# Reordered loads, blocks and chunk steps in a two-layer hybrid kernel; the last two experts' results added by one-hot products

## What was changed

At the start the parameters and tokens are loaded behind two weight loads instead of three, and the third modulation chunk is worked before the first norm's transposes; seven of these go into banks of their own. Between the layers the last two modulation chunks are worked within the combine. In the mLSTM the results come in two parts with banks of their own (heads 0, 2, 4, then the rest), and the state products of a step stand ahead of the last head of its numerators. In layer 1, experts 14 and 15 no longer scatter their results: one-hot matrices weighted by the gates, made before the experts start, place them by TensorE, while the other experts' results are read back and added before. The table in DRAM is filled first with finite values, and the output is stored in four halves.

```diff
+            if ready == "comb_done" and t in (1, 2):
+                act_mod(COMB_MODS[1 + t])
         act_rstd(len(tiles))
+
+    def ht_bank(l, which, k):
+
+        return k % (7 if (l, which) == (0, 0) else 4)
+
+    def act_first_sums():
+        for n, t in enumerate(ALL):
+            if n == 3:
+                act_mod(2)
+            act.wait_ge(S("tokens_in"), 16 * len(TOKENS))
+            act.activation(htok[:, t, :], xres[:, t, :], ACT.Square, accum_out=stat[:, n:n + 1]).then_inc(S("sum_ready"), 1)
+        act_rstd(NT)
...
+    def pe_first_norm():
+        pe.wait_ge(*pe_more("xn_ready", NT))
+
+        pe.wait_ge(S("cols_ready"), 2)
+        for k in range(7):
+            pe_norm_block(ALL, k, k)
+
+    def pe_first_norm_end():
+        pe.wait_ge(*pe_more("ht_act"))
+        pe_norm_block(ALL, 7, 0)
+        pe.wait_ge(*pe_more("ht_act", 3))
+        pe.wait_ge(*pe_more("ht_dve", 4))
...
+        def state_products(i):
+            st, d = SSD_ITER[i]
+            t = tile_of(st, d)
+            pe.wait_ge(*pe_more("ktil_ready"))
+            if i >= 2:
+
+                pe.wait_ge(S("sstate_done"), i if i == 5 else i - 1)
+            for b in range(4):
+                for lo in range(2):
+                    mm = pe.matmul(sprod(i, b)[64 * lo:64 * lo + 64], ktil[:, P * b + 64 * lo:P * b + 64 * lo + 64],
+                                   vaug[:, t, 2 * b + lo, :], start=True, stop=True)
+            mm.then_inc(S("sprod_full"), 1)
...
+        for i in range(4):
+            keep_busy(3)
+            state_products(i)
+        decays(1)
+        for n in range(4):
+            i = 4 + n
+            st, d = SSD_ITER[i]
             t = tile_of(st, d)
-            if st >= 2:
-                n = i - 4
-                if n == 0:
-                    decays(1)
-                keep_busy()
-                pe.wait_ge(S("qe_ready"), n + 1)
-                pe.wait_ge(S("sstate_done"), n_state)
-                if n:
-                    pe.wait_ge(S("num_done"), n)
-                for h in (0, 2, 4, 6, 1, 3, 5, 7):
-                    if h in (0, 4):
-                        keep_busy()
-                        pe.wait_ge(*pe_more("wts_ready"))
-                    a = 64 * (h % 2)
-                    b, j = 2 * (h % 2) + h // 6, h // 2 % 3
-                    o = psum[:, b, VA * j:VA * j + VA]
-                    pe.matmul(o, wto[n % 2][h // 4][:, h % 4, :], vaug[:, t, h, :], start=True, stop=False)
-                    mm = pe.matmul(o, qe[n % 2][a:a + 64, h // 2, :], state[d][a:a + 64, h // 2, :], start=False, stop=True)
-                mm.then_inc(S("num_full"), 1)
-                if n < 2:
-                    decays(n + 2)
-            if st < 3:
-                keep_busy()
-                pe.wait_ge(*pe_more("ktil_ready"))
-                if st == 2:
-                    pe.wait_ge(S("num_done"), d + 1)
-                elif i >= 2:
-                    pe.wait_ge(S("sstate_done"), i - 1)
-                for b in range(4):
-                    for lo in range(2):
-                        mm = pe.matmul(sprod(i, b)[64 * lo:64 * lo + 64], ktil[:, P * b + 64 * lo:P * b + 64 * lo + 64],
-                                       vaug[:, t, 2 * b + lo, :], start=True, stop=True)
-                mm.then_inc(S("sprod_full"), 1)
-                n_state += 1
-
-    NUM_BANKS = [(0, slice(0, 5, 2)), (1, slice(6, 7, 2)), (2, slice(1, 6, 2)), (3, slice(7, 8, 2))]
+            if n >= 2:
+                pe.wait_ge(S("sstate_done"), 6)
+                keep_busy(7)
+            pe.wait_ge(S("qe_ready"), n + 1)
+
+            pe.wait_ge(S("sstate_done"), max(i - 1, 4))
+            for h in NUM_ORDER:
+                if h in (0, 4):
+                    pe.wait_ge(*pe_more("wts_ready"))
+                if n and h in (0, 1):
+                    pe.wait_ge(S("num_done"), 2 * n - 1 + h)
+                if h == 6:
+
+                    pe.wait_ge(S("sstate_done"), min(i, 6))
+                    if st < 3:
+                        state_products(i)
+                a = 64 * (h % 2)
+                b, j = num_place(h)
+                o = psum[:, b, VA * j:VA * j + VA]
+                pe.matmul(o, wto[n % 2][h // 4][:, h % 4, :], vaug[:, t, h, :], start=True, stop=False)
+                mm = pe.matmul(o, qe[n % 2][a:a + 64, h // 2, :], state[d][a:a + 64, h // 2, :], start=False, stop=True)
+                if h in (4, 6):
+                    mm.then_inc(S("num_full"), 1)
+            if n < 2:
+                decays(n + 2)
+
+
+    NUM_PARTS = [[(0, slice(0, 5, 2), 0)], [(2, slice(1, 6, 2), 3), (3, slice(7, 8), 6), (1, slice(6, 7), 7)]]
...
+        def results(n, part):
+            st, d = SSD_ITER[4 + n]
+            t = tile_of(st, d)
+            parts = NUM_PARTS[part]
+            ds = slice(0, 3) if part == 0 else slice(3, 8)
+            dve.wait_ge(S("num_full"), 2 * n + part + 1)
+
+            def nheads(h):
+                return len(range(*h.indices(H)))
+
+            def of_bank(bk, h):
+                return bank(bk, nheads(h) * VA).rearrange("p (h n) -> p h n", h=nheads(h))
+
+            for bk, h, at in parts:
+                dve_step(dve.tensor_copy(den[:, 0, at:at + nheads(h)], of_bank(bk, h)[:, :, DV]))
+            dve_step(dve.tensor_scalar(den[:, 1, ds], den[:, 0, ds], -1.0, None, ALU.mult))
+            dve_step(dve.tensor_tensor(den[:, 0, ds], den[:, 0, ds], den[:, 1, ds], ALU.max))
+            lows = coq[:, t, 2, DIR1 * d:DIR1 * d + H]
+            for h, at in ([(slice(0, 5, 2), 0)] if part == 0 else [(slice(1, 8, 2), 3), (slice(6, 7), 7)]):
+                dve_step(dve.tensor_tensor(den[:, 0, at:at + nheads(h)], den[:, 0, at:at + nheads(h)], lows[:, h], ALU.max))
+            dve_step(dve.reciprocal(den[:, 0, ds], den[:, 0, ds]))
+            dst = hacc[:, t - 2, :] if d == first_dir(t) else num
+            for bk, h, at in parts:
+                last = dve.tensor_tensor(dst.rearrange("p (h n) -> p h n", h=H)[:, h], of_bank(bk, h)[:, :, 0:DV],
+                                         den[:, 0, at:at + nheads(h)].unsqueeze(2).broadcast_to([P, nheads(h), DV]), ALU.mult)
+                dve_step(last) if (bk, h, at) != parts[-1] else last.then_inc(S("num_done"), 1)
...
+            if n == 0:
+                decayed(0)
+            if n < 3:
+                weights(n + 1)
+            if n < 2:
+                dve_step(dve.scalar_tensor_tensor(og[:, n, :], og[:, n, :], 1.0, hnorm[:], ALU.add, ALU.mult))
+            if n == 3:
+                dve_ml_out(OUT_ORDER[0])
+            results(n, 0)
+            if n < 3:
+                decayed(n + 1)
+            results(n, 1)
+            dve.wait_ge(S("num_done"), 2 * n + 2)
...
+        if l == 1 and e in LASTS:
+            pe_last(e, narrow)
...
+        if l == 1:
+            act_partial()
...
 
         xt(0)
+        dve_mod(chunk)
+        if l == 1:
+            dve_mod_bias(1, 10, MODC)
+            dve_places()
         xt(1)
...
+        if l == 1:
+            dve_partial()
         y(E - 1)
...
+            if e > 0 and not (l == 1 and e - 1 in LASTS):
                 either(pool, l, e - 1, y_store, lambda l, e: y_store(l, e, narrow=True))
-        either(pool, l, E - 1, y_store, lambda l, e: y_store(l, e, narrow=True))
+        if l == 0:
+            either(pool, l, E - 1, y_store, lambda l, e: y_store(l, e, narrow=True))
...
-            if l == 0 and i == 2:
+            if l == 0 and i == 1:
+                for dst, src in PARAMS:
+                    sp.dma_start(dst, src).then_inc(S("params"), 16)
                 for dst, src in TOKENS:
                     sp.dma_start(dst, src).then_inc(S("tokens_in"), 16)
-            if l == 0 and i == NSLOT - 1:
-                sp.wait_ge(S("zeroed"), 1)
-                for dst, src in PARAMS:
-                    sp.dma_start(dst, src).then_inc(S("params"), 16)
...
+    def dve_places():
+
+        n = len(LAT)
+        oh = rtv(192, [2, NT, E])[:, :, 0:n]
+        p1 = rtv(600, [2, NT])[:, :, 0:n]
+        inl = rtv(656, [2, NT])[:, :, 0:n]
+        at, wt = rtv(664, [NT, 2])[:, 0:n], rtv(672, [NT, 2])[:, 0:n]
+        both = rtv(680, [2, NT, 2])[:, :, 0:n]
+        mine = oh[:, :, :, LASTS[0]:E]
+        gw = gatew[:, 0:n, :].rearrange("p t j -> p j t")
+        dve_step(dve.tensor_tensor(inl, inl, gw, ALU.mult))
+        dve_step(dve.tensor_tensor(gatew_over[:].rearrange("p t j -> p j t"), gw, inl, ALU.subtract))
+        dve_step(dve.tensor_tensor(both, mine, p1.unsqueeze(3).broadcast_to([P, 2, n, 2]), ALU.mult))
+        dve_step(dve.tensor_tensor(at, both[:, 0], both[:, 1], ALU.add))
+        dve_step(dve.tensor_tensor(both, mine, inl.unsqueeze(3).broadcast_to([P, 2, n, 2]), ALU.mult))
+        dve_step(dve.tensor_tensor(wt, both[:, 0], both[:, 1], ALU.add))
+
+        dve_step(dve.tensor_tensor(inl, inl, both[:, :, :, 0], ALU.subtract))
+        dve_step(dve.tensor_tensor(gw, inl, both[:, :, :, 1], ALU.subtract))
```

(202 more changed lines are left out.)

66 lines of the change are left out of this document (32 added, 34 removed).

## What the kernel has to compute

```python
for l in range(2):
    m_lat, m_ctx = mixer[l](rmsnorm(x_lat) * (1 + sc) + sh, rmsnorm(x_ctx) * (1 + csc) + csh)
    x_lat = x_lat + g_m * m_lat
    x_lat = x_lat + g_f * moe(rmsnorm(x_lat) * (1 + sc_f) + sh_f)
    ...  # x_ctx the same, in layer 0 alone
# mLSTM, per chunk of 128 and head:
num = einsum(W, v) + einsum(q, C_in, e_inter)
den = W.sum(-1) + einsum(q, n_in) * e_inter
h = num / maximum(abs(den), exp(-m_star))
C, n = sp * C + sc * S_c, sp * n + sc * n_c
# moe
for e in range(16):
    a = silu(h @ w1[e]) * (h @ w3[e])
    out = out + gates[..., e:e + 1] * (a @ w2[e])
```

## Baseline

| | us |
|---|---|
| median of 3 runs | 1279.18 (1278.51 to 1283.7) |
| the profiled execution's own time | 1270.76 |
| its span | 1268.9 |
| TensorE busy | 1091.5 (86%) |
| VectorE busy | 488.7 (39%) |
| ScalarE busy | 239.1 (19%) |
| GpSimd busy | 234.0 (18%) |
| chain that ended last: TensorE, DMA, VectorE | 72%, 12%, 8% |

### Its profile

How to read it: one execution, slowest core, us unless ns; L and a number is a source line. 1 busy time by engine, 2 the same in 40 slices (tenths; PEclk the granted TensorE clock), 3 DMA queues, 4 the chain that set the end, 5 groups by cost and what they waited for, 6 DMA issues and landing times.

```text
span 1268.9 us, 13672 instructions
## 1 busy us (share of the span) xinstructions
PE 1091.5 (86%) x5217; PEld 578.2 (46%) x5233; DVE 488.7 (39%) x889; ACT 239.1 (19%) x449; POOL 234.0 (18%) x235
## 2 busy tenths in 40 slices
PE   3899989799975999999993999998868599779992
PEld 0446455466443444444551544455544355434441
DVE  0436669452034222212226683336632433222212
ACT  2114122564032000000014321110011201000001
POOL 0201023000113533323013020000001455431001
PEclk9799989999987999999996999997759699999997
DMA  9723149803435799998989532130046399999972
GB/s 349 247 69 133 66 170 333 294 2 157 175 133 208 296 412 412 410 415 331 414 351 363 177 107 92 67 133 1 1 200 259 114 363 412 412 417 418 424 317 114
DMA packets 72861, 309.79 MB, mean 244 GB/s; under 512 B 10285, under 2 KB 12525, under 8 KB 55627
## 3 DMA queue, kind: packets, MB, share of 16 engines
q1 hardware_dynamic: 61627, 291.10, 58.7%
q0 software_dynamic: 10288, 14.37, 3.3%
q10 hardware_dynamic: 864, 3.15, 0.6%
HBM read 308.41 MB, written 15.34 MB: 255 GB/s over the span
## 4 chain that ended last, share of the span: by engine, by line
PE 72%; DMA 12%; DVE 8%; ACT 3%; issue 3%; SPq 1%; POOL 1%; ACTq 0%; DVEq 0%; POOLq 0%
PE psum L1949 10%; DMA arena<-in_moe_w 9%; PE psum L1952 9%; PE psum L1310 8%; PE psum L1215 7%; PE psum L1984 6%; PE psum L582 5%; PE psum L1979 4%; PE psum L574 3%; PE psum L402 2%; PE psum L1323 2%; PE psum L1561 1%; PE psum L1560 1%; PE psum L892 1%; PE psum L1095 1%
## 5 line engine op out<-in xcount | busy, mean ns | idle before, releaser
L2065 POOL DMA_INDIRECT arena<-hdram,idxl x128 | 129.0, 1008 | 269.5 <-DVE arena L2024 175.0
L2039 DVE TENSOR_TENSOR arena<-arena,psum 128x512 f32<-128x512 f32 x32 | 22.0, 688 | 278.3 <-PE psum L1949 148.9
L1310 PE MATMUL psum<-arena,ring 128*128 128x512 f32 (+1 forms) x256 | 97.8, 539 | 0.0
L1949 PE MATMUL psum<-arena 128*64 128x256 f32 x736 | 82.8, 381 | 7.1 <-DMA arena<-in_moe_w 5.8
L1949 PE MATMUL psum<-ring,arena 128*64 128x256 f32 x672 | 77.4, 387 | 12.2 <-DVE arena L2024 8.6
L1215 PE MATMUL psum<-ring,arena 128*128 128x512 f32 x192 | 85.2, 606 | 1.5 <-ACT arena L1200 1.5
L1952 PE MATMUL psum<-ring,arena 128*128 128x512 f32 x176 | 78.4, 603 | 5.7 <-DVE arena L2024 4.9
L1239 POOL TENSOR_TENSOR xres<-xres,arena 128x512 f32<-128x512 f32 x12 | 15.2, 1269 | 349.6 <-DVE arena L1228 349.6
L402 PE MATMUL psum<-ring,spad 128*32 128x512 f32 x384 | 57.9, 730 | 24.9 <-DMA ring<-in_w_mod 17.9
L2007 ACT ACTIVATE arena<-psum 128x512 f32<-128x512 f32 x32 | 19.1, 597 | 283.1 <-PE psum L1979 175.2
L582 PE MATMUL psum<-ring,arena 128*128 128x512 f32 (+1 forms) x192 | 69.0, 522 | 0.0
(11 more groups left out here) (383 smaller groups left out, 1513.3 us busy)
## 6 DMA issues: line engine op xcount, KB each, us to landing
arena<-in_moe_w SPq DMA_DIRECT2D x48, 2048.0 KB, 14.9
ring<-in_moe_w SPq DMA_DIRECT2D x48, 2048.0 KB, 14.2
ring<-in_w_mod SPq DMA_DIRECT2D x24, 2048.0 KB, 8.7
ring<-in_od_w_in SPq DMA_DIRECT2D x6, 2048.0 KB, 8.6
ring<-in_ev_w_in SPq DMA_DIRECT2D x3, 2048.0 KB, 12.9
arena<-ydram SPq DMA_DIRECT2D x6, 1024.0 KB, 7.0
ring<-in_ev_w_out SPq DMA_DIRECT2D x2, 2048.0 KB, 9.9
ring<-in_od_w_out SPq DMA_DIRECT2D x2, 2048.0 KB, 8.0
```

The lines of the kernel that those rows point to most:

```text
L1310: mm = pe.matmul(bank(bk, tok.stop - tok.start), w[:, k, P * (b % 4):P * (b % 4) + P], hT[:, k, tok], start=k == 0, stop=k == KD - 1)
L1949: mm = pe.matmul(psum[64 * g:64 * g + 64, hbank(e, j), 0:256], xT[b][:, k, 0:64], w[:, k, 256 * g:256 * g + 256], start=k == 0, stop=k == ...
L2065: pool.indirect_dma_start(xq[e % NX][:, 256 * g:256 * g + 256], None, xrows(l), bass.IndirectOffsetOnAxis(ap=idxl[:, g, e:e + 1], axis=0), ...
```

## Timing with the edit

Run time stayed within half a per cent, down by 0.43%.

The changed kernel took 1273.53 us in the median of 8 runs (1271.31 to 1277.22), the kernel before 1278.33 (1276.37 to 1283.7): a ratio of 0.9957, with a 95% interval of 0.9939 to 0.9974. That is 4.8 us less; 12.5 had been forecast. The time lies inside the range that was given, and the change of 0.4% in the class within 0.5%, which had been given a chance of 0.20. The profile of before that is shown above is of an execution 7.6 us under the median of its kernel (1270.76 us), so the change is read against a second profile of the same kernel as well, taken in the experiments (1279.77 us, span 1277.9).

What follows compares the result with a forecast made beforehand. It took chains of hand-overs, not an engine, to bound the kernel where the change acts; -14 (mLSTM) -9 (end) +6.5 (placing) +2.5 (seam) +1.5 (start) = -12.5 us, so 1,266.7, rounded to 1,267. Range 1,257 to 1,277 us.

Steps and rivals of the forecast that it cites:

- the class within 0.5%: Whole kernel: a time within 0.5% of the kernel before, chance 0.20; faster had 0.74, slower 0.06.
- The mLSTM, forecast as 14 us less: Four mLSTM chunk steps: results in two parts under other products, state products earlier; 3.5 us each off, 14 in all.
- less if the clock stays low: mLSTM: the proviso that the 14 us saving shrinks if TensorE's clock stays at its lower level.
- a low clock: mLSTM products stay at 0.80 us, saving only 6; with placing and both chunk waits costing 15 together, 1,279 us.
- The seam, forecast as 2.5 us lost: Between the layers: VectorE waits inside the combine for a late modulation chunk; 2.5 us lost net of chunk work saved later.
- The end, forecast as 9 us less: After the last expert's product: 10 us instead of 19.5, but expert 14's products cost some 2.5; 9 net off.
- The placing, forecast as 6.5 us lost: Start of layer 1's experts: small VectorE steps, transposes and copies delay them 6.5 us, shifting the whole weight stream.
- The start (the reordered loads and first norm), forecast as 1.5 us lost: Kernel start: tokens land some 5 us earlier, but a sum waits for the third chunk, transposes precede the fourth; 1.5 lost.
- a numerator take 11 us at the lower clock: mLSTM: a numerator needs 7 us at the full clock and 11 at the lower one, 0.80 us a pair of products.

## Afterwards

### Why the prediction promised too much: the order came as read, the clock did not

The main cause of the small gain: the change left out idle products (products of TensorE whose results nobody reads) ahead of the first numerator of the mLSTM's second half. TensorE stood still for 2.05 us there, waiting for the numerator's weights from VectorE, worked 2 us at the full clock, and then the granted clock went to half and stayed there through all four numerators. With three pairs of idle products put back in that place and nothing else changed, the kernel took 1263.2 us instead of 1273.5. A second cause is the work on modulation chunks put inside the combine between the layers (the seam): with it alone put back behind the norm's sums, the kernel took 1268.5 us, and with both, 1257.7 us. With both losses away it came out 19 us under the kernel before; with them the change was worth 4.8.

- **The mLSTM, forecast as 14 us less: mis-sized, the step that failed.** It counted what the hand-overs between TensorE and VectorE cost and let the products have the clock that they had before, with "less if the clock stays low" beside it. In the first two numerators the hand-overs went away as read: the results' parts under the products, the state products with no wait. But with the old mLSTM put back the kernel took 1277.3 us, so the new one brought 3.8 us (5.4 by the ratios to the kernel before). A pair of products took 0.80 us through most of the stage, and the stage 59.8 us; with the idle products back 50.8. The 3.8 us and the 10.3 that the idle products give add up to 14.1, so the forecast's 14 is what the order is worth with the idle products kept. The forecast named the clock as its weak point and priced the wrong case as the likely one, though the diff shows that the idle products go; for a low clock it had put 6 us. The Trainium skill ("TensorE: Matmul & The Clock Gate", Part 1) says that "the default state is throttled, and activity releases the throttle"; the runs agree in part: with the idle products the granted clock was 1.00 in the first two stretches, but without them it stayed at 0.50 in a stretch of 15.80 us in which TensorE was busy for 15.47.
- **The seam, forecast as 2.5 us lost: mis-sized.** The traces show 6.5 us more from the seam's first modulation product to layer 1's gate products, and undoing it gave 5.0 us back. The forecast counted a wait for one chunk (the third, 8.0 us in the trace) and took most of it back for the work saved behind; it didn't add that the fourth chunk holds VectorE a second time, for 5.1 us, with the last tile's addition, norm and transposes all behind it.
- **The end, forecast as 9 us less: about right, though its parts give 7.** The forecast set 10 us against 19.5 behind the last expert's product and 2.5 us for expert 14's products, which is 7.0 and not 9. In the traces it takes 7.8 us instead of 19.5 from the last expert's last product to the last addition, the products for expert 14 cost 2.9 us, and from the last addition to the end of the span, where the output now goes out in halves, it takes 2.6 us instead of 4.7, which was not counted. That makes 11 us. No run put the old end back, so this stands on the traces alone.
- **The placing, forecast as 6.5 us lost: the loss is there, its size is not settled.** VectorE and TensorE make the one-hot matrices between the first expert's transpose and its product, which came 13.2 us behind the start of the transpose, where it had come 2.15 us behind, and 9.8 to 10.7 in four other kernels that left the placing there. From the start of the first transpose to the second expert's first product the kernel before took 13.1 us in one profile and 19.1 in the other, the kernels with the placing in its place 20.3 to 23.8; so the placing costs between 1 and 11 us there, by which profile of before it is held against. The forecast let the whole weight stream shift by the loss; in the traces a part is taken up, as from that transpose to the last expert's last product the kernels with the placing differ by 1.6 us only (239.7 to 241.3). With the places made before the transpose the kernel took 1274.3 us, no less than 1273.5. Something else holds the engines in this stretch too, signals that come up to 6 us late with no row behind them; their cause was not found.
- **The start (the reordered loads and first norm), forecast as 1.5 us lost: more than that in most traces.** In the changed kernel the seam begins 1.7 and 2.1 us later than in the two profiles of before (667.8 and 667.4). In five other kernels with the same start it begins at 669.6 to 672.8, up to 5.4 us later. No run put the old start back, and what makes it vary stays open.
- **The sum.** The forecast was 12.5 us less. The mLSTM brought 10 us less than its term, the seam cost 2.5 us more than its own, the end brought 2 us more. Against the measured 4.8 this leaves 5 us for the start and the placing together, forecast as 8; that is a remainder and not a measurement. The forecast also let a numerator take 11 us at the lower clock; sixteen pairs at 0.73 us from start to start are 11.6.

### What to carry to other kernels

Where products are packed more tightly, look for what kept TensorE's clock up in the old order, and price the new order at both levels: here the lower one took back 10 of 14 us. Work that waits for a load goes behind additions that are ready, not between them. Before a change of half a per cent is explained from one profile of before, take a second: two profiles of the same kernel here had spans 9 us apart.

### What the runs showed of the hardware that was not expected

- The clock of the changed kernel did not fall in the gap before the first numerator (869.6 to 871.7) but behind it: the products ran at 0.49 us a pair until 873.7, then at 0.80, and the granted clock was 0.50 in every stretch from there to 931.4, although TensorE was busy for 52.1 of these 57.7 us. With the idle products put back it fell inside a wait of 4.9 us ahead of the third numerator (1.00 until 894.0, 0.50 from 894.5). In the kernel before it came back for the third numerator in one execution (0.96) and not in another (0.50).
- In six of the eight profiles idle time of an engine at the start of layer 1's experts was ended by a signal with no visible sender. In three of them nothing was held by it: ScalarE waited some 7 us for the first expert's product, and VectorE's next step on it came 8.8 us behind the product's start, where it came 9.1 us behind in the profile of before without such a signal. In the three others (the changed kernel, the one with the places made earlier, and the kernel before, repeated) engines stood still for it. In the repeated profile of before the signal came 6 us behind the product that sends it by the program; meanwhile the DMA queues moved 1.13 MB of weights and a few gathers.
